# A hybrid decoder trunk on one core: the first projection cut into column groups, and the order of the first pass

## The chip, the cores and the metric
The program runs on one core of one Trainium2 chip. A core has TensorE (PE in the profile; PEld is its weight load), VectorE (DVE), ScalarE (ACT), GpSimd (POOL) and SyncE (SP), and 16 DMA engines that all issuing engines share. The metric is the device time of one execution in microseconds (us): the median over runs. The kernel before takes 1717.68 us (three runs, 1715.31 to 1717.69).

## The reference
The input x is 256 tokens by 1024, float32. Two layers follow, each of two halves:

```
h = rms_norm(x, norm_mix[layer])
z = h @ w_in[layer]                      # 1024 x 2564: ten groups of 256 columns, and 4 forget logits
fq, fk, fv, ff, dq, dk, dv, cq, ck, cv, su = jnp.split(z, SPLIT_POINTS, axis=-1)
fox_o  = forgetting_attention(rms_norm(fq), rms_norm(fk), fv, ff + b_forget)
dil_o  = dilated_attention(rms_norm(dq), rms_norm(dk), dv, rel_bias)
diff_o = diff_attention(rms_norm(cq), rms_norm(ck), cv, rel_bias, lam, ...)   # p[0] - lam * p[1]
s5_o   = s5_mixer(su, ...)                                    # complex diagonal scan over time, GLU
x = x + concat([fox_o, dil_o, diff_o, s5_o]) @ w_out[layer]
x = x + peer(rms_norm(x, norm_ffn[layer]), peer_wq, peer_keys, peer_u, peer_v)
```

peer is the retrieval: each token's 8 heads pick 16 of 16384 experts by product keys, so 128 rows of 1024 floats from table_u and 128 from table_v for each token; gelu of the dot products with the u rows, times a softmaxed gate, weighs the v rows.

## The kernel before
**Passes.** A pass n is one block of 128 tokens (a partition for each) in one layer: four passes, n = 0 and 1 the two blocks of layer 0, n = 2 and 3 those of layer 1. A pass has a mixing part (projection, four kinds of heads, output projection), a search (queries, scores, best 16, ids) and a gather (128 slots; for each one indirect DMA of a row per token from table_u, L1252, and one from table_v, L1257, into rings of eight buffers, ring_u and ring_v). The gather of pass n runs beside the mixing and the search of pass n + 1. Only the mixing and the search of pass 0 have no gather beside them; that stretch is called the opening here.

**Order.** Every engine runs its instructions in program order. plan_steps (L126) returns one list of steps (name, pass, part), and each engine walks it (walk, L330) and emits its own instructions of every step; semaphores join the engines. So the list sets the order on each engine, and a step's wait on one engine holds back all that stands later in the list on that engine. The DMAs of SP are a list of their own in the sync block (L348 to L418).

**The opening's list (L164).** First "lines" (bias rows of the relative positions: a small matmul with one-hot buckets, L1014, copied out by ACT, L432, stored to DRAM as lines, spread by a DMA into toep, and loaded skewed as bias, L383 to L394); then "rows 0" (x transposed, L995, and scaled into hT, L464 and L674), "square 0", "phases 0", "tables 0", "phases 1", "mean 0", "tables 1". The S5 tables are made here for both layers: phases n (DVE, L604) builds an angle for each state and time and reduces it; tables n (ACT, L434: two Sin of 128 by 1024 after a table load; DVE, L617: cosine from half angles, input matrices bx); turned n (PE, L1003, four transposes; DVE, L659, copy out). Those of layer 1 are stored to DRAM by SP (L406) and come back in pass 2.

**The projection.** "project k" (L1016) takes the k-th 128 of the 1024 inputs against all 2564 columns: six matmuls into six PSUM banks (BANK_CUTS, L50). Its weights are chunks of 1.28 MB in five slots of W (win); all six banks finish with chunk 7. For pass 0 SP issues chunks 0 to 4 at the start, then waits for lines_copied, stores lines, waits for lines_out, issues toep, and only then chunks 5 to 7. "z" (L472, L706) copies the banks to zq (queries, S5 input su, forget logits ff) and zkv (keys, values), scaled.

**The heads (middle, L130).** "s5 in", "bu" (input matmuls, L1050), "turn back" (L760), "scan" (L777) and "turn on" (L785) are the S5 mixer; "qk sums" and "qk scale" (L715, L733) normalise all queries and keys; "keys k" transposes q and k of one kind (differential, forgetting, dilated in turn); "logits", "softmax", "differ", "weights", "heads" are the attention. Head groups 0 and 1 are differential, 2 is forgetting (logits 4 and 5), 3 is dilated (logits 6 and 7). Then "co sums", "y", "gate rows", "glu", "gated", "mixed rows", "out" (L1182), "rows 1", "gain", "query 0" (L1194) and "mean 1", and in the last list of L166 "score 0", "best 0", "pairs 0", "ids 0" (L920), which releases the first gathers; "query 1" to "query 3" stand between them.

Of the kernel before, what the change touches and what calls it, by code (L numbers as in the profile page):

```python
# [8 lines left out]
ALU = mybir.AluOpType  # L9
# [34 lines left out]
IN_ORDER = [0, 4, 7, 10, 3, 1, 5, 8, 2, 6, 9]  # L44
# [5 lines left out]
BANK_CUTS = [0, 512, 1024, 1412, 1796, 2180, IN_W]  # L50
# [75 lines left out]
def plan_steps():  # L126
# [29 lines left out]
    def do(names, n):  # L156
# [43 lines left out]
def trunk(nc, x_in, w_in, w_out, row_in, gain_ffn, s5_in, glu_w, peer_wq, keys_t, table_u, table_v,  # L200
          rel_bias, const_in, bucket_in, out):
    ctx = ExitStack()
    with ctx:
# [38 lines left out]

        T = W[:, 0:8192]
# [20 lines left out]
        sq = T[:, 4096:5632]  # L264
# [84 lines left out]
        def _(sp):  # L349
            sp.dma_start(line, bucket_in).then_inc(line_in, 16)  # L350
            sp.dma_start(tab, rel_bias).then_inc(line_in, 16)
            sp.dma_start(cst[:, :], const_in).then_inc(cst_in, 16)
            sp.dma_start(x[:, :, :], x_in.rearrange("(b p) d -> p b d", p=P)).then_inc(x_load, 16)
# [5 lines left out]
            for n in range(PASSES):  # L359
# [4 lines left out]
                for k in range(3):  # L364
                    load_chunk(n, k)
                    if n == 0 and k < DEPTH:
                        sp.dma_start(s5p[k], s5_in[k]).then_inc(s5_in_done[k], 16)
                if n:
                    sp.wait_ge(sc_used, 4 * n)
                for k in range(3, WIN_SLOTS):  # L370
                    load_chunk(n, k)
                if b == 0:
                    if layer:
# [982 lines left out]
```

## Time and profile before
| what | us |
|---|---|
| median of three runs | 1717.68 |
| the profiled execution | 1717.87 |
| its span, first to last instruction | 1716.1 |
| first gather issued | 164.52 |
| PE busy, of the span | 1454.1 (85%) |
| DVE busy | 1131.2 (66%) |
| ACT busy | 454.0 (26%) |
| POOL busy | 1101.2 (64%) |

The profile is one execution. Its rows of slices give the busy share of each engine in 40 equal parts of the span; the chain of waits goes back from the last instruction to what released it; the timeline lists instructions in order of time, with the idle time before one and what ended it; a table by windows gives busy time, granted TensorE clock (1.00 is 2.4 GHz, 0.50 is 1.2 GHz) and the DMA engines' busy share of a stretch. A float32 matmul stands in the trace as two records.

### The profile page before, as it was taken

The numbers are of one execution on the slowest core, as the hardware profiler recorded it, in microseconds if no ns is written. First come the engines' busy times: TensorE is split into PE (matmuls) and PEld (weight loads), VectorE is DVE, ScalarE is ACT, GpSimd is POOL, SyncE is SP. The second block draws the span as 40 slices with busy tenths as digits, with TensorE's granted clock in tenths as the row PEclk, the third lists the DMA queues.
The fourth block names the chain that finished last, engine by engine and source line by source line (L and its number), as shares of the span: only waits on it lengthen the run. The fifth ranks groups of instructions, "written<-read, shape, count | busy, mean of one in ns | idle before, by whom it ended". The sixth has DMA issues, their size and how long they took to land.

```text
span 1716.1 us, 15782 instructions
## 1 busy us (share of the span) xinstructions
PE 1454.1 (85%) x4750; PEld 775.9 (45%) x4750; DVE 1131.2 (66%) x2748; ACT 454.0 (26%) x1108; POOL 1101.2 (64%) x1028
## 2 busy tenths in 40 slices
PE   6689797998997599888998689999999867777777
PEld 3468344554474245444464244555456323233333
DVE  5844779875447687876547786886548985445543
ACT  2431224433212134343212122434222122111111
POOL 0001746777775655777775755777776777777775
PEclk9879898999999899999998899999999889999999
DMA  7713999999999999999999999999999999999998
GB/s 314 272 62 136 405 414 409 363 354 383 403 401 412 412 412 378 409 409 409 408 401 411 411 405 340 410 409 384 400 401 406 408 371 368 410 407 408 408 409 319
DMA packets 177915, 645.71 MB, mean 376 GB/s; under 512 B 17658, under 2 KB 19194, under 8 KB 172968
## 3 DMA queue, kind: packets, MB, share of 16 engines
q0 software_dynamic: 147456, 536.94, 79.8%
q1 hardware_dynamic: 30376, 107.78, 16.0%
q8 instruction: 39, 0.64, 0.2%
q14 instruction: 44, 0.36, 0.1%
HBM read 642.01 MB, written 4.73 MB: 377 GB/s over the span
## 4 chain that ended last, share of the span: by engine, by line
PE 29%; DMA 24%; POOL 20%; DVE 13%; issue 12%; ACT 2%; SPq 0%; POOLq 0%; DVEq 0%
DMA ring_u<-table_u,ids 18%; PE ps L1230 18%; POOL ring_v L1257 10%; POOL ring_u L1252 10%; PE ps L1027 5%; DVE ring_u L955 4%; DMA ring_v<-table_v,ids 3%; PE ps L1190 2%; DMA lines<-ring_u 1%; DMA W<-w_in 1%; ACT diag L582 1%; ACT acts L573 1%; PE ps L1095 1%; DVE W L934 0%; DVE W L936 0%
## 5 line engine op out<-in xcount | busy, mean ns | idle before, releaser
L1230 PE MATMUL ps<-ring_v,diag 128*128 128x512 f32 x2048 | 976.2, 631 | 208.2 <-ACT diag L582 160.2
L955 DVE CUSTOM_DVE_ANT_0 ring_u<-ring_u,h 128x1024 f32<-128x1024 f32 x512 | 616.3, 1225 | 381.0 <-DMA ring_u<-table_u,ids 305.3
L1252 POOL DMA_INDIRECT ring_u<-table_u,ids x512 | 549.5, 1073 | 330.6 <-DVE ids L941 164.1
L1230 PEld LDWEIGHTS ps<-ring_v,diag 128*128 128x128 f32 x2048 | 400.9, 201 | 738.4 <-issue 642.9
L1257 POOL DMA_INDIRECT ring_v<-table_v,ids x512 | 551.5, 1077 | 269.8 <-PE ps L1230 157.9
L573 ACT ACTIVATE acts<-dots,small 128x4 f32<-128x4 f32 x128 | 38.0, 297 | 994.8 <-DVE dots L955 974.4
L582 ACT ACTIVATE diag<-cst,weights 128x128 f32<-128x128 f32 x512 | 163.5, 390 | 29.4 <-DVE weights L964 29.4
L1027 PE MATMUL ps<-W,hT 128*128 128x384 f32 (+2 forms) x384 | 143.6, 533 | 11.5 <-DMA W<-w_in 7.5
L1027 PEld LDWEIGHTS ps<-W,hT 128*128 128x128 f32 x384 | 74.1, 194 | 80.5 <-issue 36.9
L1204 PE MATMUL ps<-hT,W 128*128 128x128 f32 x896 | 102.5, 276 | 1.5 <-DMA W<-peer_wq 1.5
L1204 PEld LDWEIGHTS ps<-hT,W 128*128 128x128 f32 x896 | 101.3, 192 | 3.4 <-issue 3.2
L573 ACT ACT_TABLE_LOAD x42 | 53.9, 1283 | 21.3 <-issue 17.6
L1190 PE MATMUL ps<-W,hT 128*128 128x512 f32 x128 | 58.8, 610 | 0.8 <-DVE hT L869 0.8
L964 DVE TENSOR_TENSOR weights<-acts,gates 128x4 f32<-128x4 f32 x128 | 20.9, 163 | 53.3 <-ACT acts L573 53.3
L955 DVE DVE_READ_ACCUMULATOR2_ANT dots<- 128x1 f32 x512 | 42.1, 82 | 0.0
L1095 PE MATMUL ps<-W 128*128 128x256 f32 (+1 forms) x128 | 34.7, 356 | 7.3 <-ACT W L518 5.4
L1190 PEld LDWEIGHTS ps<-W,hT 128*128 128x128 f32 x128 | 24.8, 197 | 30.5 <-issue 29.3
L518 ACT ACTIVATE W<-ps,small 128x128 f32<-128x128 f32 (+1 forms) x64 | 26.0, 419 | 15.8 <-DVE small L805 15.7
L1095 PEld LDWEIGHTS ps<-W 128*128 128x128 f32 x128 | 23.9, 214 | 13.2 <-issue 10.1
L804 DVE TENSOR_REDUCE small<-ps 128x4 f32<-128x512 f32 (+1 forms) x16 | 15.2, 953 | 18.1 <-PE ps L1102 10.1
L1105 PE MATMUL ps<-bias,cst 128*128 128x128 f32 (+1 forms) x96 | 25.8, 355 | 0.0
L934 DVE TENSOR_TENSOR W<-W,cst 128x512 f32<-128x512 f32 x32 | 22.2, 694 | 1.1
(245 smaller groups left out, 1036.3 us busy)
## 6 DMA issues: line engine op xcount, KB each, us to landing
W<-w_in SPq DMA_DIRECT2D x32, 1282.0 KB, 12.2
W<-peer_wq SPq DMA_DIRECT2D x14, 2048.0 KB, 20.8
W<-w_out SPq DMA_DIRECT2D x4, 4096.0 KB, 21.5
ring_u<-table_u,ids POOLq DMA_INDIRECT x512, 10.5
ring_v<-table_v,ids POOLq DMA_INDIRECT x512, 10.4
ring_u<-peer_wq SPq DMA_DIRECT2D x2, 2048.0 KB, 15.1
W<-keys_t SPq DMA_DIRECT2D x4, 1024.0 KB, 8.8
toep<-lines SPq DMA_DIRECT2D x1, 2048.0 KB
```

The source lines that it names most:

```text
L518: a.activation(pbuf[:, i, 0:nk], lg[:, i * nk:(i + 1) * nk], ACT.Exp, bias=small[:, 72 + i:73 + i], accum_out=small[:, 80 + i:81 + i]).the ...
L573: a.activation(acts[:, g * RING_G:(g + 1) * RING_G], dots[:, g * RING_G:(g + 1) * RING_G], ACT.Gelu_apprx_tanh, scale=ffn_rstd[n % NB]).th ...
L582: a.activation(diag[:, s, :], ident, ACT.Copy, scale=weights[:, s:s + 1]).then_inc(diag_ready, 1)
L955: v.tensor_tensor_reduce(ring_u[:, s, :], ring_u[:, s, :], h[:, b, :], 1.0, 0.0, ALU.mult, ALU.add, dots[:, s:s + 1]).then_inc(dots_done, 1)
L1027: mm = pe.matmul(ps[:, 2 + i, 0:c1 - c0], hT[:, k, :], win[:, slot, c0:c1], start=(k == 0), stop=(k == KC - 1))
L1095: pe.matmul(dst, q, k, start=True, stop=False)
L1105: mm = pe.matmul(dst, ident, bias[:, t, SEQ - nk:SEQ], start=False, stop=True)
L1190: mm = pe.matmul(ps[:, 2 + c, :], hT[:, k, :], wout_v[:, k, c * 512:(c + 1) * 512], start=(k == 0), stop=(k == KC - 1))
L1204: mm = pe.matmul(ps[:, 6 + q % 2, i * P:(i + 1) * P], wq_at(n, q)[:, k, i * P:(i + 1) * P], hT[:, k, :], start=(k == 0), stop=(k == KC - 1))
L1230: mm = pe.matmul(ps[:, c, :], diag[:, s, :], ring_v[:, s, c * 512:(c + 1) * 512], start=(k == 0), stop=(k == SLOTS - 1), skip_group_check= ...
L1252: gp.indirect_dma_start(ring_u[:, k % RING, :], None, table_u, bass.IndirectOffsetOnAxis(ap=ids[:, b, k:k + 1], axis=0)).then_inc(u_in[k % ...
L1257: gp.indirect_dma_start(ring_v[:, k % RING, :], None, table_v, bass.IndirectOffsetOnAxis(ap=ids[:, b, k:k + 1], axis=0)).then_inc(v_in[k % ...
```

## The change
Only the opening (pass 0) is rebuilt; the other passes change in the order of z's columns (IN_ORDER), in how the same 2564 columns are cut over the six banks, and in which engine copies which bank out.

- **Column groups.** The columns are reordered: group 0 is cq, su, ck, cv (1024 columns), group 1 is fk, fv, fq, ff (772), group 2 is dk, dv, dq (768). For pass 0 each group's weights (all 1024 inputs) are held whole: group 0 in W, group 1 in ring_u, group 2 in ring_v. Step "columns i" (i from 0 to 11) is the i % 4-th quarter of the inputs (two 128-blocks, two banks each) of group i // 4.
- **Order of the opening.** Group 0 is projected first; "z" is split in three; "qk sums" and "qk scale" are split by kind of head; columns 4 to 11 stand between the steps of the differential heads and S5. "turn on 0" and "turn on 1" now stand before "qk scale 1".
- **Layer 1's S5 tables.** "phases 1" moves from the front to behind "gated", "tables 1" and "turned 1" to between "query 0" and "score 0"; the store to DRAM (s5_dram) moves behind the loads of the late query weights.
- **SP.** x is loaded in two halves, the first ahead of the constants; then layer 0's S5 parameters, group 0 in four loads of 1 MB and row; then lines, the wait for it, toep (384 wide, not 512), group 1 in two loads, the wait for toep, bias, group 2 in two loads, and the rest.

```diff
-BANK_CUTS = [0, 512, 1024, 1412, 1796, 2180, IN_W]
+BANK_CUTS = [0, 512, 1024, 1536, 1796, 2308, IN_W]
+FIRST_CUTS = (0, 1024, 1796, IN_W)
@@ plan_steps
-    first = [["lines"], ["rows 0", "square 0", "phases 0", "tables 0", "phases 1", "mean 0", "tables 1"]] + project + \
-        [["row", "z", "turned 0", "turned 1"]] + middle + \
-        [["score 0", "best 0", "pairs 0", "query 1", "score 1", "ids 0", "query 2", "score 2", "query 3", "score 3"]]
+    first = [["lines", "rows 0", "square 0", "mean 0", "phases 0", "tables 0"],
+             ["columns 0", "columns 1", "columns 2", "columns 3", "z 0", "row"],
+             ["columns 4", "s5 in", "lam", "qk sums 1", "columns 5", "turned 0", "bu", "qk scale 2"],
+             ["keys 0", "turn back 0", "columns 6", "logits 0", "softmax 0", "turn back 1"],
+             ["columns 7", "z 1", "logits 2", "differ 0", "scan 0"],
+             ["weights 0", "columns 8", "softmax 1", "scan 1", "qk sums 2"],
+             ["heads 0", "columns 9", "differ 1", "qk scale 3", "turn on 0"],
+             ["weights 1", "keys 1", "columns 10", "logits 4", "columns 11", "logits 5", "softmax 2", "z 2", "qk sums 3", "turn on 1"],
+             ["weights 2", "heads 1", "inverse 2", "qk scale 1"],
+             ["keys 2", "heads 2", "logits 6", "co sums"]] + middle[10:14] + \
+        [["out 0", "gated", "phases 1"], ["mixed rows 1", "out 1", "out 2", "rows 1", "square 1", "gain"],
+         ["query 0", "tables 1", "turned 1", "mean 1"],
+         ["score 0", "best 0", "pairs 0", "query 1", "score 1", "ids 0", "query 2", "score 2", "query 3", "score 3"]]
@@ PE
+            def first_columns(n, i):
+                group, part = i // 4, i % 4
+                if i == 0:
+                    pe.wait_ge(rows_dve, 1)
+                    pe.wait_ge(rows_act, 4)
+                elif i == 4:
+                    pe.wait_ge(lines_copied, 1)
+                elif i == 8:
+                    pe.wait_ge(z_dve, 3)
+                    pe.wait_ge(z_act, 2)
+                if group == 0:
+                    pe.wait_ge(first_in[part], 16)
+                elif part % 2 == 0:
+                    pe.wait_ge(first_in[2 + 2 * group + part // 2], 16)
+                for k in range(2 * part, 2 * part + 2):
+                    for bank in range(2 * group, 2 * group + 2):
+                        c0, c1 = BANK_CUTS[bank:bank + 2]
+                        a0 = c0 - FIRST_CUTS[group]
+                        mm = pe.matmul(ps[:, z_bank(0, bank), 0:c1 - c0], hT[:, k, :], first_at[group][:, k, a0:a0 + c1 - c0],
+                                       start=(k == 0), stop=(k == KC - 1))
+                        if k == KC - 1:
+                            mm.then_inc(z_ps, 1)
@@ SP
+            for k in range(4):
+                load_columns(0, slice(2 * k, 2 * k + 2), k)
+            sp.dma_start(row[:, :], row_in[0].partition_broadcast(P)).then_inc(row_load, 16)
+            sp.wait_ge(lines_copied, 1)
+            sp.dma_start(lines, line_sb).then_inc(lines_out, 16)
+            sp.wait_ge(lines_out, 16)
+            spread = bass.AP(lines.tensor, 0, [[512, 2 * NH], [0, P], [1, TOEP_W]])
+            sp.dma_start(toep, spread).then_inc(toep_out, 16)
+            for k in range(2):
+                load_columns(1, slice(4 * k, 4 * k + 4), 4 + k)
+            sp.wait_ge(toep_out, 16)
+            for i in range(2 * NH):
+                skew = bass.AP(toep.tensor, i * P * TOEP_W + P - 1, [[TOEP_W - 1, P], [1, SEQ]])
+                sp.dma_start(bias[:, i, :], skew).then_inc(bias_in, 16)
+            for k in range(2):
+                load_columns(2, slice(4 * k, 4 * k + 4), 6 + k)
```

## Rows read from the trace of the kernel before
**Rows 1.** Table by windows: the opening, and all that follows it.
```profile
core 0: us, PE busy (x) PEld busy (x) DVE busy (x) ACT busy (x) POOL busy (x), PEclk, DMA share, GB/s
0.00:164.52 164.52, 123.82 (x581) 89.02 (x582) 97.27 (x265) 50.47 (x108) 0.20 (x5) 0.88 0.52 195
164.52:1716.10 1551.58, 1330.31 (x4171) 686.84 (x4169) 1033.88 (x2483) 403.52 (x1000) 1100.98 (x1024) 0.95 1.01 396
```
**Rows 2.** DMA issues of the first 12 us: KB each, median us from issue to landing.
```profile
x<-x_in SPq DMA_DIRECT2D x1, 1024.0 KB, 8.0
...
cst<-const_in SPq DMA_DIRECT2D x1, 347.0 KB, 3.9
```
**Rows 3.** Timeline, PE to 62 us: start, duration, engine, line, operation.
```profile
9.93 1.86 PE L1014 MATMUL ps<-ring_u 34*8 34x512 f32 x2 [9.93 <-DMA x<-x_in]
11.72 1.97 PE L995 MATMUL ps<-cst,x 128*128 128x128 f32 x8
15.03 23.55 PE L1027 MATMUL ps<-W,hT 128*128 128x512 f32 x60 [1.34 <-DVE hT L674]
46.11 14.77 PE L1027 MATMUL ps<-W,hT 128*128 128x512 f32 x36 [7.54 <-DMA W<-w_in]
```
**Rows 4.** Timeline of SP's issues of lines, toep and bias.
```profile
12.44 0.30 SPq L383 DMA_DIRECT2D lines<-ring_u  x1
...
29.37 0.77 SPq L386 DMA_DIRECT2D toep<-lines  x1
...
43.01 3.86 SPq L394 DMA_DIRECT2D bias<-toep  x8
```
**Rows 5.** Table by windows: toep alone, early heads, forgetting logits.
```profile
32.00:34.00 2.00, 2.00 (x8) 1.18 (x7) 1.79 (x7) 0.00 (x0) 0.00 (x0) 1.00 0.52 204
72.00:75.00 3.00, 2.37 (x11) 2.38 (x12) 3.00 (x4) 1.86 (x3) 0.00 (x0) 0.50 0.68 274
86.50:91.90 5.40, 5.37 (x33) 5.40 (x34) 4.11 (x14) 0.38 (x1) 0.00 (x0) 0.68 0.01 3
```
**Rows 6.** Timeline of the S5 tables: layer 0's first and last, then layer 1's.
```profile
16.16 0.17 DVE L610 TENSOR_TENSOR small<-small,ring_v 128x8 f32<-128x8 f32 x1 [1.64 <-ACT small L426]
...
35.21 0.29 DVE L657 TENSOR_SCALAR s5t<-ring_v 128x256 f32<-128x256 f32 x1
...
44.54 1.28 ACT L437 ACT_TABLE_LOAD   x1
45.83 1.06 ACT L437 ACTIVATE ring_v<-ring_v 128x1024 f32<-128x1024 f32 x1
...
46.80 1.04 ACT L438 ACTIVATE ring_v<-ring_v 128x1024 f32<-128x1024 f32 x1
...
47.87 1.23 DVE L624 TENSOR_TENSOR ring_v<-ring_v 128x1024 f32<-128x1024 f32 x1 [3.58 <-ACT ring_v L438]
...
55.84 0.29 DVE L655 TENSOR_SCALAR h<-h,cst 128x128 f32<-128x128 f32 x1
```
**Rows 7.** Timeline of the heads: S5 input, softmaxes, scale, turn on, heads 2.
```profile
63.65 3.84 PE L1050 MATMUL ps<-W,s5t 128*128 128x128 f32 x32 [1.66 <-ACT W L486]
...
76.45 0.69 DVE L804 TENSOR_REDUCE small<-ps 128x4 f32<-128x512 f32 x1 [0.58 <-PE ps L1105]
...
90.39 0.42 DVE L757 TENSOR_TENSOR zkv<-zkv,row 128x256 f32<-128x256 f32 x1
...
93.10 1.22 DVE L788 TENSOR_TENSOR W<-s5t,W 128x1024 f32<-128x1024 f32 x1
...
96.58 1.48 PE L1142 MATMUL ps<-zkv,W 128*128 128x64 f32 x8 [0.74 <-ACT W L528]
...
102.77 0.66 DVE L804 TENSOR_REDUCE small<-ps 128x4 f32<-128x512 f32 x1
...
104.40 0.37 ACT L518 ACTIVATE W<-ps,small 128x128 f32<-128x128 f32 x1
```
**Rows 8.** Timeline of the search: from the end of query 0 to the first gather.
```profile
144.96 0.60 ACT L558 ACTIVATE W<-ps 128x512 f32<-128x512 f32 x1 [7.01 <-PE ps L1204]
...
145.70 1.13 PE L1214 MATMUL ps<-W 128*128 128x128 f32 x8 [0.78 <-ACT W L558]
...
146.87 0.89 DVE L882 MAX8 W<-ps 128x8 f32<-128x128 f32 x4 [7.57 <-PE ps L1214]
...
164.52 1.07 POOL L1252 DMA_INDIRECT ring_u<-table_u,ids  x1 [164.07 <-DVE ids L941]
```

More of the change, by code:

```diff
@@ L299, in trunk @@
         win_in = [sem(f"win_in{k}") for k in range(WIN_SLOTS)]
+        first_in = [sem(f"first_in{k}") for k in range(KC)]
         wq_in = [sem(f"wq_in{k}") for k in range(2)]
+        wq_early_in = [sem(f"wq_early_in{k}") for k in range(2)]
         row_load, s5_load, glu_load, ffn_load, wout_load, keys_load = (
@@ L363, in _ @@
                     sp.wait_ge(h_ready, n)
[L364 to L368, printed above, removed]
+                    for k in range(3):
+                        load_chunk(n, k)
                     sp.wait_ge(sc_used, 4 * n)
[L370 to L373, printed above, removed]
+                    for k in range(3, WIN_SLOTS):
+                        load_chunk(n, k)
+                    if b == 0:
                         sp.wait_ge(mixed_ready, n)
-                    sp.dma_start(row[:, :], row_in[layer].partition_broadcast(P)).then_inc(row_load, 16)
-                    if layer:
+                        sp.dma_start(row[:, :], row_in[layer].partition_broadcast(P)).then_inc(row_load, 16)
                         sp.wait_ge(s5_out, 16 * layer)
@@ L436, in tables @@
                 a.wait_ge(s5_ang, 2 * n + 2)
-                a.activation(sinT, ang, ACT.Sin).then_inc(s5_sin, 1)
-                a.activation(cosT, ang, ACT.Sin, scale=0.5).then_inc(s5_sin, 1)
+                a.activation(sinT, angs[n], ACT.Sin).then_inc(s5_sin, 1)
+                a.activation(cosT, angs[n], ACT.Sin, scale=0.5).then_inc(s5_sin, 1)
             def square(n, i):
@@ L474, in z_out @@
                 a.wait_ge(rstd, 2 * n + 1)
-                for bank, dst in ((1, zq[:, 512:1024]), (3, zkv[:, b, 384:768]), (4, zkv[:, b, 768:1152]), (5, zkv[:, b, 1152:1536])):
+                kv = zkv[:, b, :].rearrange("p (s k) -> p s k", s=2)
+                for bank, dst in ((1, kv[:, :, 512:768]), (2, kv[:, :, 0:256]), (4, kv[:, :, 256:512]), (5, zq[:, 256:512])):
+                    if n == 0 and bank // 2 != i:
+                        continue
                     a.wait_ge(z_ps, 6 * n + bank + 1)
-                    c0, c1 = BANK_CUTS[bank:bank + 2]
-                    a.activation(dst, ps[:, 2 + bank, 0:c1 - c0], ACT.Copy, scale=mix_rstd).then_inc(z_act, 1)
+                    src = ps[:, z_bank(n, bank), 0:BANK_CUTS[bank + 1] - BANK_CUTS[bank]]
+                    a.activation(dst, src if bank == 5 else by(src, 256), ACT.Copy, scale=mix_rstd).then_inc(z_act, 1)
             def s5_inputs(n, i):
@@ L731, in qk_sums @@
-                v.reciprocal(small[:, 96:128], small[:, 96:128]).then_inc(qk_inv, 1)
+                done = z_counts(n, (None, 0, 1, 2)[i])
+                v.wait_ge(z_dve, done[0])
+                v.wait_ge(z_act, done[1])
+                if i in (0, 2):
+                    v.tensor_tensor(f, zq[:, FF:FF + NH], row[:, R_BF:R_BF + NH], ALU.add).then_inc(f_bias, 1)
+                c0, c1 = ((0, 768), (512, 768), (0, 256), (256, 512))[i]
+                s2 = sq_first if i else sq
+                step.free(v.tensor_tensor(s2[:, 0, 0:c1 - c0], zq[:, c0:c1], zq[:, c0:c1], ALU.mult))
@@ L1232, in add_rows @@
                     mm.then_inc(v_used, 1)
-            walk({"lines": lines_out, "turned": turned, "rows": rows, "project": project, "s5 in": s5_inputs, "bu": bu, "keys": keys,
+            walk({"lines": lines_out, "turned": turned, "rows": rows, "project": project,
+                  "columns": first_columns, "s5 in": s5_inputs, "bu": bu, "keys": keys,
                   "logits": logits, "weights": head_weights, "heads": heads, "y": s5_y, "gate rows": gate_rows, "glu": glu_out,
```

160 lines of the change are left out of this document (90 added, 70 removed).

## The prediction
> **What bounds the kernel now.** I read the row of slices first, then the table by windows. From the first gather on, the DMA engines are busy all the time (share 1.01, 396 GB/s, for 1551.6 us); before it they are busy half the time (0.52) [rows 1]. The chain of waits names the gathers' landings and the products of the v rows over and over in the second stretch. The bytes of that stretch are untouched by the change, and the new bank cuts hold the same 2564 columns, so I leave its 1551.6 us as they are, give or take 2 us. What counts is the time of the first gather, 164.52, released by the first ids [rows 8]; a microsecond there is a microsecond of the kernel. The profiled execution took 1717.87 us for a span of 1716.1, and is 0.2 us over the median of the runs; I sum against 1717.87.
>
> Then the timeline of the opening. It has three parts. To 61 us PE projects: five chunks, an idle 7.5 us for a weight chunk, three chunks [rows 3]. To 105 us DVE leads. From 117 to 145 us PE leads (out, query 0), and from 146.87 DVE finds the ids. The change rebuilds the first two parts and puts work of 21 us (phases 1, tables 1) out of the first into the third. So two sums: how much earlier query 0 ends, and what the moved tables cost behind it.
>
> **Front.** PE starts when x and constants are in: 9.93. The queue's first 1.44 MB had landed then, and the first 0.41 MB (to the constants) 3.9 us after issue at 1.45, so 5.35 [rows 2, 3] (the bytes are from the code). Now it needs 0.93 MB; between the two points that is 7.6 (bounds 5.4 and 9.9). Lines, transposes and hT keep their 5.1 us (9.93 to 15.03): columns 0 starts at 12.7. Group 0 is 8192 columns of 1024-input work; a chunk is 2564, and the two rows of projection give (23.55 - 14.77) / 2 = 4.39 us a chunk, and 14.77 - 3 x 4.39 = 1.6 us lost at a start after idling [rows 3]. So 3.2 x 4.39 + 1.6 = 15.6, out at 28.3.
>
> **Group 1's data.** SP still stands at the wait for lines. Before, lines landed at 29.37 behind 9.66 MB; the queue moves 0.4 MB/us, and now 5.85 MB stand ahead, so 29.4 - 3.8 / 0.4 = 19.9. toep then runs alone at 204 GB/s, share 0.52: half of the engines carry it [rows 5]. It took 13.6 us (29.37 to 43.01) for 2.1 MB [rows 4]; 1.57 MB take 7.7 + 3.4 = 11, to 31. Group 1's first load (1.58 MB) has half of its bytes queued behind toep on those engines: 0.79 MB at 0.2 MB/us is 3.9. Checked on before: chunk 5, 0.64 MB behind toep, 3.1 us, gives 46.1, and PE restarted at 46.11. So columns 4 can start at 34.8 (bounds 31, toep off the path, and 38, toep no faster for its narrower rows). PE idles 28.3 to 34.8, almost the old 7.5 us, and "s5 in" is queued behind columns 4 on PE.
>
> **DVE meanwhile.** phases 0 and tables 0 ran 16.16 to 35.5 [rows 6]. They begin 2.3 us sooner by the data and 1.7 later by mean 0, now ahead of them with two table loads: 36 for the end. z 0, row, qk sums 1 are 4 us: 40. PE: columns 4 is 1544 of 2564 columns, 2.64 us, + 1.6 for the cold start, 39.0; s5 in 0.4; columns 5 to 42.1; turned 0 and its copy 1.4; bu 3.84 [rows 7]: 47.4. Hence PE, not DVE, is late here. keys 0 1.0, columns 6 2.64, logits 0 about 2.2 (1.8 to 3.5 with the clock): softmax 0 on DVE at 53.3.
>
> **Where DVE leads.** From softmax 0 to the end of a qk scale DVE took 76.45 to 90.81 = 14.4 us without a gap [rows 7]. The same row of steps stands here (softmax 0, turn back 1, differ 0, scan 0, softmax 1, scan 1, heads 0, differ 1, qk scale 3), plus z 1 0.6, the first half of the split sums 2.1, the forget scalars 0.6: 17.7, so 71.0. PE puts columns 7 to 9 beside it at no cost (7.9 us in 17).
>
> **Where PE leads again.** keys 1, which needs that scale, stands before columns 10, logits 4, columns 11, logits 5, and softmax 2 needs them all. keys 1 1.0; two column steps 5.3; logits 4 and 5, 32 records, took 5.4 at clock 0.68 [rows 5], so 3.6 at full clock and 6.9 at half, I take 3.6 as the columns lie between; 1.6 for the start after idling: 11.5, to 82.5. DVE has only turn on 0 (3.7, three of 1.22 [rows 7]) for it. Then in a row: softmax 2 0.9, its four exps 1.5, z 2 on ACT 1.1 (behind the exps), qk sums 3 2.0, turn on 1 4.0, heads 1 and inverse 0.5, qk scale 1 1.6: 11.6, to 94.1. Before, that scale had ended at 90.81: the early start is eaten. But the turn on (8.1 us of DVE from 93.10) is now done. keys 2 0.8, ACT's copies 1.3, heads 2 1.3 (1.48 before), logits 6 and 7 half of the forgetting ones' products, 1.8 to 3.5, I take 3.3 (cold), softmax 3 0.9: dilated exps at 101.8 against 104.40. y 0, now tight before weights 3, gives back 0.4. Query 0 ends 2.2 us earlier. Bounds: 5 us later (all PE steps at half clock from 71 on, and the later toep), and 16 earlier (all of DVE's stalls between 36 and 94 gone, since its work there is 41 us of 58).
>
> **phases 1** on DVE (about 8.5 us, as 16.16 to the sines of layer 0) lies beside out 0 to out 2 (16 us of PE): nothing. If out were shorter than it, x would wait for the difference.
>
> **tables 1 behind query 0.** ACT runs in order; its part of query 0, the copy of the queries, waits for PE's last product and stands before the two Sin. Let Q be that end, 144.92 before. Copy 0.04 + 0.60; table load 1.28; Sin, 45.83 to 47.84, 2.0 [rows 6, 8]: Q + 3.95. DVE from its first product to bx: 47.87 to 56.13, 8.3 [rows 6]: Q + 12.25. turned 1 on PE stands before score 0, four transposes, 0.7 to 0.85: Q + 13.1. score 0, its 8 records 1.13 at full clock [rows 8], near 1.97 after 12 us of idle PE (the transposes at the start, 8 records too [rows 3]): Q + 15.1. DVE's copy and mean 1 are done by then. best 0 began at 146.87 = Q + 1.95: 13.1 late. Bounds 12.3 and 13.6; value 12.8. Nothing hides it: DVE, ACT and PE each wait for one another here. Queued behind the waiting transposes on PE: score 0, query 1 to 3; behind the Sin on ACT: mean 1 and the exps of ids 0. The tables' store, 1.5 MB, 9.7 us in before's trace, starts at Q + 14.8 and the gathers, which wait for it too, at Q + 32: hidden.
>
> Here the trace and a rule part. A table load took 1.28 us and the Sin began 0.01 us after it [rows 6]. The Trainium skill (ScalarE: Activation LUTs, What ACT_TABLE_LOAD costs) adds a drain of about 1380 ns to each switch; by that the exposed switch would make it 1.4 us later, 1729.9. I go by the row.
>
> **Sum.** 164.52 - 2.2 + 12.8 = 175.1; 1717.87 + 10.6 = 1728.5.
>
> **Rivals.**
> A. DVE packed: PE's columns fall wholly into gaps, query 0 ends 16 us earlier, and the first gather is at 164.52 - 16 + 12.8 = 161.3: 1714.7, faster. It decides as soon as the front gains over 12.8. For it: DVE starts 21 us sooner. Against it: softmax 2 needs columns 10 and 11 on PE. 7 in 100.
> B. The tables do hide (Sin before the copy of the queries, or PE free to score): 1715.7, or up to 5 us more if part is exposed. Against it stands the order of the list. 4 in 100.
> C. Half clock. With only small products between waits PE was granted 0.50 at 72 to 75 us [rows 5]. If columns 4 to 11 (eight steps of 2.64) ran so, each takes 2.6 more; those on the path (4, 5, 6, 10, 11) make 13, less the 3.2 of cold starts already counted: 1738. Against it: each is a dense block. 10 in 100. The Trainium skill (TensorE: Matmul & The Clock Gate, A second HAM failure mode: psum-queue depth-cycling) describes such a case, short idles between bursts that keep throwing the clock back; this trace shows the low clock only among small products.
> D. The front gains 7 to 12.8 (toep early, no stall at softmax 2): within 1718 to 1723. 11 in 100.
>
> **How the numbers follow.** The forecast, front between -3 and +7 of gain, has 68 in 100: 1723.5 to 1734. The range adds most of D and part of C: 1717 to 1736. Faster than before by over 0.2% (3.4 us, about what can be told from no change): A and B, 8 in 100; within it: D's lower part and the rest of B, 8; slower 84.
>
> **What would show it.** Columns 4 near 35 behind a PE gap of 6 us; qk scale 1 ending near 94; a gap of 12 us on PE between query 0 and turned 1 with Sin inside; best 0 about 15 us behind query 0's end; first gather near 175; the rest 1551 us. I am wrong if query 0 ends before 133, or if the Sin starts before query 0 is out, or if the gathers' stretch changes by more than 3 us.

## The result, and the profile after

The changed kernel takes 1728.95 us (median of ten runs, 1727.25 to 1733.16), the kernel before 1717.69 us (ten runs): a ratio of 1.0067, 95% interval 1.0054 to 1.0080, slower by 11.3 us. The forecast was 1728.5.

The profiled execution of the changed kernel took 1732.64 us for a span of 1730.8, so it is 3.7 us above its median; the readings below say where that matters. The table by windows, cut at the first gather, stands against [rows 1] (span, then PE, PEld, DVE, ACT and POOL busy with their counts, granted clock, DMA share, GB/s):

```profile
0.00:176.41 176.41, 124.62 (x579) 88.53 (x580) 98.12 (x273) 54.77 (x113) 0.20 (x4) 0.84 0.48 179
176.41:1730.80 1554.39, 1334.73 (x4174) 687.42 (x4172) 1032.60 (x2483) 403.63 (x1000) 1105.89 (x1024) 0.95 1.00 395
```

The first gather went from 164.52 to 176.41. The rest went from 1551.6 to 1554.4 us, and in the other kernels below it lay between 1548.7 and 1556.2, whatever their opening was: that difference is not the change's.

The timeline of PE in the opening, the place of [rows 3]. The gap before columns 4 (line 1097 out of ring_u) is the old one, 8.02 us and ended by a weight load; "s5 in" (L1122) stands behind it:

```profile
7.38 1.87 PE L1076 MATMUL ps<-ring_u 34*8 34x512 f32 x2 [7.38 <-DMA cst<-const_in]
...
12.49 15.63 PE L1097 MATMUL ps<-W,hT 128*128 128x512 f32 x32 [1.35 <-ACT hT L511]
36.14 4.61 PE L1097 MATMUL ps<-ring_u,hT 128*128 128x512 f32 x8 [8.02 <-DMA ring_u<-w_in]
40.59 0.38 PE L1122 MATMUL ps<-cst,zq 128*128 128x128 f32 x2
...
71.73 3.81 PE L1097 MATMUL ps<-ring_v,hT 128*128 128x512 f32 x8
...
93.18 0.69 PE L1153 MATMUL ps<-cst,zkv 128*128 128x128 f32 x2 [7.04 <-DVE zkv L816]
...
134.49 9.04 PE L1292 MATMUL ps<-hT,ring_u 128*128 128x128 f32 x64
155.91 1.11 PE L1070 MATMUL ps<-cst,ring_v 128*128 128x128 f32 x4 [12.38 <-DVE ring_v L707]
156.81 1.91 PE L1302 MATMUL ps<-W 128*128 128x128 f32 x8
```

The last three lines are the loss: between query 0 and the transposes of "turned 1" PE idles 12.38 us. ACT's timeline shows the Sin inside that gap, behind the copy of the queries (L611), and the table load of 1.28 us ahead of them:

```profile
143.57 0.60 ACT L611 ACTIVATE W<-ps 128x512 f32<-128x512 f32 x1 [8.64 <-PE ps L1292]
144.18 1.28 ACT L484 ACT_TABLE_LOAD   x1
145.47 1.06 ACT L484 ACTIVATE ring_v<-ring_v 128x1024 f32<-128x1024 f32 x1
```

DVE's timeline of softmaxes 0, 2 and 3 (L863) and of what follows, against [rows 7, 8]:

```profile
53.54 0.69 DVE L863 TENSOR_REDUCE small<-ps 128x4 f32<-128x512 f32 x1
...
81.79 0.69 DVE L863 TENSOR_REDUCE small<-ps 128x4 f32<-128x512 f32 x1 [7.38 <-PE ps L1187]
...
101.09 0.69 DVE L863 TENSOR_REDUCE small<-ps 128x4 f32<-128x512 f32 x1 [1.82 <-PE ps L1190]
...
130.28 1.22 DVE L934 TENSOR_TENSOR x<-x,ps 128x1024 f32<-128x1024 f32 x1 [6.67 <-PE ps L1275]
...
147.58 1.23 DVE L676 TENSOR_TENSOR ring_v<-ring_v 128x1024 f32<-128x1024 f32 x1 [11.69 <-ACT ring_v L485]
...
158.77 0.89 DVE L941 MAX8 W<-ps 128x8 f32<-128x128 f32 x4 [0.69 <-PE ps L1302]
```

Softmax 0 comes 22.9 us earlier than before, softmax 2 10.5 us (it began at 92.30 before), softmax 3 1.7 us, the end of query 0 1.4 us. The head start runs off inside the heads, in two places. Between softmax 0 and softmax 2 it loses 12.4 us, and DVE waits 7.38 of them for softmax 2. Between softmax 2 and softmax 3 it loses 8.8 us: there DVE waits for "z 2", does its sums and "turn on 1" (4.0 us) and only then the scale of the dilated heads, for which PE idles 7.04 us (the line at 93.18); before, that scale was done ahead of softmax 2. The search sees of the head start only what is left at query 0's end.

### The profile page after: what moved, and what is told of

Read it like the earlier page. It is cut to its first block, busy times and chain, and to the rows that moved or that the text cites. A ratio compares the mean times of both kernels' runs of the same rounds, so it can differ in the third digit from the quotient of the medians.

```text
span 1730.8 us, 15803 instructions
## 1 busy us (share of the span) xinstructions
PE 1459.3 (84%) x4750; PEld 776.0 (45%) x4750; DVE 1130.7 (65%) x2756; ACT 458.4 (26%) x1113; POOL 1106.1 (64%) x1028
## 4 chain that ended last, share of the span: by engine, by line
PE 28%; POOL 27%; DMA 22%; issue 13%; DVE 8%; ACT 2%; SPq 0%; POOLq 0%; DVEq 0%
DMA ring_u<-table_u,ids 17%; PE ps L1318 17%; POOL ring_u L1341 14%; POOL ring_v L1346 13%; PE ps L1112 4%; DMA ring_v<-table_v,ids 3%; PE ps L1275 2%; DVE ring_u L1014 1%; PE ps L1292 1%; PE ps L1097 1%; DMA ring_u<-w_in 1%; ACT diag L635 1%; DVE W L840 1%; DMA lines<-ring_u 1%; ACT acts L626 1%
## 5 line engine op out<-in xcount | busy, mean ns | idle before, releaser
L1112 PE MATMUL ps<-W,hT 128*128 128x512 f32 (+2 forms) x288 | 105.2, 522 | 2.7 <-DVE hT L726 2.7
L1112 PEld LDWEIGHTS ps<-W,hT 128*128 128x128 f32 x288 | 54.6, 190 | 55.4 <-issue 50.2
L1275 PEld LDWEIGHTS ps<-W,hT 128*128 128x128 f32 x128 | 24.7, 197 | 30.8 <-issue 29.6
L863 DVE TENSOR_REDUCE small<-ps 128x4 f32<-128x512 f32 (+1 forms) x16 | 15.3, 955 | 25.4 <-PE ps L1187 14.2
L1190 PE MATMUL ps<-bias,cst 128*128 128x128 f32 (+1 forms) x96 | 24.5, 339 | 0.0
L1227 PEld LDWEIGHTS ps<-zkv,W 128*128 128x128 f32 x144 | 20.2, 211 | 6.0 <-issue 6.0
## 6 DMA issues: line engine op xcount, KB each, us to landing
W<-w_in SPq DMA_DIRECT2D x4, 1024.0 KB, 11.5
```

The costliest lines, as they stand in the source:

```text
L1112: mm = pe.matmul(ps[:, 2 + i, 0:c1 - c0], hT[:, k, :], win[:, slot, c0:c1], start=(k == 0), stop=(k == KC - 1))
L1190: mm = pe.matmul(dst, ident, bias[:, t, SEQ - nk:SEQ], start=False, stop=True)
L1275: mm = pe.matmul(ps[:, 2 + c, :], hT[:, k, :], wout_v[:, k, c * 512:(c + 1) * 512], start=(k == 0), stop=(k == KC - 1))
```

## The experiments

Times are medians; each ratio is to the kernel before, run beside it on the same chip. "Q to gather" is from the start of ACT's copy of query 0's output to the first gather in the profiled run.

| kernel | us (runs) | ratio, 95% | softmax 0 / 2 / 3 begin | Q to gather | first gather |
|---|---|---|---|---|---|
| before | 1717.69 (10) | 1 | 76.45 / 92.30 / 102.77 | 19.6 | 164.52 |
| after | 1728.95 (10) | 1.0067, 1.0054 to 1.0080 | 53.54 / 81.79 / 101.09 | 32.8 | 176.41 |
| e1 | 1719.56 (10) | 1.0000, 0.9980 to 1.0020 | 51.96 / 80.05 / 99.35 | 25.2 | 165.41 |
| e2 | 1715.01 (10) | 0.9984, 0.9972 to 0.9997 | 52.33 / 80.46 / 99.75 | 19.6 | 160.15 |
| e3 | 1727.10 (6) | 1.0075, 1.0045 to 1.0104 | 73.94 / 89.22 / 99.69 | 32.8 | 174.43 |
| e4 | 1723.30 (6) | 1.0021, 1.0004 to 1.0038 | 52.79 / 76.74 / 96.03 | 32.8 | 170.94 |
| e5 | 1726.00 (10) | 1.0040, 1.0018 to 1.0062 | 51.24 / 79.98 / 99.27 | 32.8 | 171.67 |
| e6 | 1732.61 (1) | none | 52.78 / 81.09 / 100.38 | 32.8 | 175.69 |
| e7 | 1715.74 (12) | 0.9970, 0.9953 to 0.9987 | 52.60 / 81.09 / 100.38 | 20.2 | 163.02 |
| e11 (e7 again) | 1712.46 (12) | 0.9957, 0.9939 to 0.9974 | 53.32 / 82.21 / 101.49 | 20.2 | 161.23 |
| e9 | 1716.45 (12) | 0.9991, 0.9971 to 1.0010 | 74.14 / 89.43 / 99.90 | 20.2 | 161.90 |
| e8 | 1708.92 (6) | 0.9929, 0.9905 to 0.9953 | 50.37 / 74.30 / 93.60 | 20.2 | 157.64 |
| e10 | 1705.64 (6) | 0.9905, 0.9879 to 0.9932 | 50.66 / 74.60 / 89.39 | 20.2 | 150.60 |

The table also shows how much single executions differ. Up to softmax 0, after, e1, e2, e4, e7 and e11 have the same steps in the same order, and softmax 0 lies between 51.96 and 53.54.

**Are the moved tables the whole loss?** One kernel moves them a place, one leaves them out, and a third adds them to the kernel before.

e1, "tables 1" one place forward, so that the Sin stand ahead of ACT's copy of the queries:

```diff
-         ["query 0", "tables 1", "turned 1", "mean 1"],
+         ["tables 1", "query 0", "turned 1", "mean 1"],
```

> One step of the changed kernel's list moves: tables 1 stands before query 0 instead of behind it, so that ScalarE does its two Sin before it waits for the query products. Theory (the loss is ScalarE's place behind query 0): Sin at 135 us, done at 138.3, DVE has bx ready at 146.6, score 0 starts near 147.4 instead of 156.8, best 0 near 149.3 instead of 158.8, first gather 167 instead of 176.4; the kernel near 1719.6, a ratio to before of 1.001. Rival (DVE's 8.3 us of table work is what counts, wherever it stands): first gather stays within 2 us of 176, the kernel at 1727 to 1729.

Timeline of PE in e1, behind query 0:

```profile
132.74 7.41 PE L1292 MATMUL ps<-hT,ring_u 128*128 128x128 f32 x64
144.92 1.11 PE L1070 MATMUL ps<-cst,ring_v 128*128 128x128 f32 x4 [4.76 <-DVE ring_v L707]
```

One place in the list takes 7.6 us off PE's gap (12.38 to 4.76) and off the time from Q to the gather (32.8 to 25.2). The ratio falls by 0.0067, 11.5 us, with intervals that leave 7 to 16. What is left of the gap is DVE's 8.3 us of tables, which now begin inside query 0 but outlast it.

e2, layer 1 without tables of its own (left out here: the edits by which layer 1 reads layer 0's tables and magnitudes, so this kernel leaves a part of the computation out):

```diff
-        [["out 0", "gated", "phases 1"], ...
+        [["out 0", "gated"], ...
-         ["query 0", "tables 1", "turned 1", "mean 1"],
+         ["query 0", "mean 1"],
```

> The changed kernel without phases 1, tables 1 and turned 1: layer 1 uses layer 0's S5 tables and magnitudes, so that part of the computation is left out. Theory (front gains about 2.5 us, the moved tables cost 13): best 0 starts 2 us behind the end of query 0, first gather at 163.1, the kernel near 1715.6, a ratio to before of 0.999. Rival 1 (the front itself lost time, and the tables are partly hidden): first gather above 168, the kernel above 1721. Rival 2 (phases 1 also holds back out): then out 2 and query 0 end earlier than in the changed kernel by over 1 us too, and the kernel is below 1714.

Q to gather is 19.6 us again, exactly as before the change, so the tables' whole price behind query 0 is 32.84 - 19.56 = 13.3 us. And with the front as changed and no tables at all the kernel is 0.16% (interval 0.03 to 0.28) faster than before: 2.7 us (0.5 to 4.8), all that the front gains. The profiled first gather is 3 us earlier than expected, as softmax 0 already is 1.2 us earlier than in after and query 0 took about 7.4 us for after's 9.04. DVE's wait for the output projection shows where "phases 1" lay. This is e2's; after's is the line at 130.28 above, with 6.67:

```profile
128.94 1.22 DVE L934 TENSOR_TENSOR x<-x,ps 128x1024 f32<-128x1024 f32 x1 [16.01 <-PE ps L1275]
```

phases 1 fills 9.3 of those 16.0 us and costs nothing.

e3, the kernel before, with only "phases 1", "tables 1", "turned 1" and their store put where the change puts them (the store's edit is left out):

```diff
-    first = [["lines"], ["rows 0", "square 0", "phases 0", "tables 0", "phases 1", "mean 0", "tables 1"]] + project + \
-        [["row", "z", "turned 0", "turned 1"]] + middle + \
+    first = [["lines"], ["rows 0", "square 0", "phases 0", "tables 0", "mean 0"]] + project + \
+        [["row", "z", "turned 0"]] + middle[:14] + \
+        [["out 0", "gated", "phases 1"], ["mixed rows 1", "out 1", "out 2", "rows 1", "square 1", "gain"],
+         ["query 0", "tables 1", "turned 1", "mean 1"]] + \
```

> The kernel before with only the other half of the change: phases 1 behind gated, tables 1 and turned 1 between query 0 and score 0, their store behind the late query weights; the projection, its loads and the order of the heads are those of before. Theory (projection ends by its weights and TensorE, not by DVE, so that taking 21 us from DVE there brings at most 1 us, and the tables cost 13.1 behind query 0): the projection still ends near 61, first gather 176.5 to 177.7, the kernel 1729 to 1731, a ratio of 1.007. Rival (the moved tables are not what costs; the column groups are): first gather within 2 us of 164.5, the kernel at 1716 to 1719.

PE's timeline of e3, query 0 and "turned 1":

```profile
132.52 9.04 PE L1206 MATMUL ps<-hT,ring_u 128*128 128x128 f32 x64
153.92 1.11 PE L1010 MATMUL ps<-cst,h 128*128 128x128 f32 x4 [12.37 <-DVE h L657]
```

The gap is the changed kernel's to 0.01 us (12.37), and the ratio, 1.0075, cannot be told from the changed kernel's 1.0067. The loss needs no column group. It also says something of the groups that the forecast had not separated: in e3 softmax 0 is at 73.94, 20 us behind after's, and softmax 3 at 99.69, no later than after's 101.09. Five executions of the changed front (after, e1, e2, e7, e11) have softmax 3 between 99.35 and 101.49, and e9, the other kernel with before's front less the tables, has it at 99.90. So the column groups, ordered as in the change, show no gain there. Of the 3.1 us by which e3's softmax 3 leads before's, 1.7 are the start: e3's projection begins at 13.34, before's at 15.03, with the same loads ahead. About 1.4 us are left for the tables leaving the front. The same start is most of why the first gather (174.43) and the median lie 2 us under what was expected.

**Where does the head start go?** e4 puts "columns 10" and "columns 11" ahead, out of the stretch between DVE's scale of the forgetting heads and softmax 2:

```diff
-             ["heads 0", "columns 9", "differ 1", ...
-             ["weights 1", "keys 1", "columns 10", "logits 4", "columns 11", "logits 5", ...
+             ["heads 0", "columns 9", "columns 10", "differ 1", ...
+             ["weights 1", "columns 11", "keys 1", "logits 4", "logits 5", ...
```

> The changed kernel with columns 10 before weights 1 (into the 3.8 us for which TensorE idles there) and columns 11 between weights 1 and keys 1, instead of both between keys 1 and logits 5. Theory (softmax 2 waits for TensorE's queue, 7.4 us of idle DVE): softmax 2 starts near 77.6 instead of 81.8, qk scale 1 ends 89 instead of 93.1, first gather 172 instead of 176.4, the kernel near 1725. Rival (the data of the last group or DVE's serial work limit): softmax 2 moves by under 1 us and the kernel stays at 1728 to 1729.

DVE's timeline in e4:

```profile
76.74 0.69 DVE L863 TENSOR_REDUCE small<-ps 128x4 f32<-128x512 f32 x1 [3.07 <-PE ps L1187]
```

DVE's wait for softmax 2 falls from 7.38 to 3.07 us and softmax 2 comes 5.1 us earlier, of which 0.8 was there at softmax 0 and 4.3 are the edit's; 5.1 us are still there at softmax 3, and the ratio falls by 0.0046 (7.9 us, the intervals leave 4 to 12).

e10, made from e8 below (its diff is against e8), moves the four calls of "turn on 1" (4 us of DVE) from ahead of "qk scale 1" to behind it:

```diff
-             ... "z 2", "qk sums 3", "turn on 1"],
-             ["weights 2", "heads 1", "inverse 2", "qk scale 1"],
+             ... "z 2", "qk sums 3"],
+             ["weights 2", "heads 1", "inverse 2", "qk scale 1", "turn on 1"],
```

> e8_all with turn on 1 behind qk scale 1, not before it. In e8_all DVE sits idle for over 6 us between qk scale 1 (85.6) and softmax 3 (93.6), while turn on 1's 4.0 us stand ahead of qk scale 1, on which keys 2, heads 2 and the dilated logits wait. Theory: qk scale 1 ends at 81.6, softmax 3 at 89.6, y 0 still behind logits 7, first gather 153.6 instead of 157.6, the kernel near 1705, ratio 0.991. Rival (heads 2's copy on DVE then waits behind turn on 1, or the S5 output gets late): less than 1.5 us of gain, 1707 to 1709.

DVE's timeline in e10: the scale's last multiply and the turn on behind it, then softmax 3:

```profile
81.52 0.42 DVE L816 TENSOR_TENSOR zkv<-zkv,row 128x256 f32<-128x256 f32 x1
81.97 1.22 DVE L851 TENSOR_TENSOR W<-s5t,W 128x1024 f32<-128x1024 f32 x1
...
89.39 0.69 DVE L863 TENSOR_REDUCE small<-ps 128x4 f32<-128x512 f32 x1 [1.31 <-PE ps L1190]
```

Softmax 3 comes 4.2 us earlier than in e8 (93.60) and 11.7 earlier than in after, because "keys 2" waits for the scale and for no turn on. The profiled first gather comes 7.0 us earlier than e8's, but 2.2 of these are TensorE's clock in the output projection (7.59 us for its first twelve records in e8, 5.42 in e10; see the last section). The medians differ by 3.3 us, and the intervals of the two ratios overlap, so of e10 over e8 only the place in the timeline is shown.

**The weights of group 1.** toep's eight outermost rows kept it at a DMA share of 0.52 [rows 5]. The Trainium skill (DMA: Bandwidth & Descriptors, Rules for kernel authors) says that a slowest dimension of less than 16 confines a DMA to that many engines; by that, half of the 16, which the row agrees with. e5 spreads toep with the 128 partitions outermost:

```diff
-            spread = bass.AP(lines.tensor, 0, [[512, 2 * NH], [0, P], [1, TOEP_W]])
-            sp.dma_start(toep, spread).then_inc(toep_out, 16)
+            spread = bass.AP(lines.tensor, 0, [[0, P], [512, 2 * NH], [1, TOEP_W]])
+            sp.dma_start(toep.rearrange("a p n -> p a n"), spread).then_inc(toep_out, 16)
```

> The changed kernel with toep's spread written with its 128 copies outermost and the 8 lines within, not the other way round: the same bytes and the same places. Theory (half of the DMA engines carried toep because its outermost dimension is 8; group 1's weights wait behind it on those engines): DMA share near 1.0 while toep runs alone instead of 0.52, toep landed near 27.6 instead of 31.3, columns 4 starts at 31.5 to 32 instead of 35 to 36. From there DVE's z 0 (36.7) holds s5 in, so softmax 0 comes at 49.8 instead of 53.5 and the first gather 3 to 3.8 us earlier, ratio to before 1.005. Rival (DRAM to DRAM copies run at half share however they are cut, or small rows limit): share stays near 0.5, columns 4 stays at 35 to 36, no gain.

Windows of after and then of e5. The last line of each is the time from toep's issue to bias's; the lines above it are stretches of 1 us in which every packet is under 2 KB, so of toep's rows (1536 bytes) and not of group 1's (3088):

```profile
22.30:23.30 1.00, 1.00 (x4) 0.44 (x3) 0.97 (x2) 0.00 (x0) 0.00 (x0) 1.00 0.53 201
20.30:31.30 11.00, 7.82 (x19) 3.17 (x17) 8.38 (x18) 3.98 (x4) 0.00 (x0) 1.00 0.80 257
```

```profile
22.50:23.50 1.00, 1.00 (x4) 0.47 (x3) 0.97 (x2) 0.00 (x0) 0.00 (x0) 1.00 1.02 369
24.50:25.50 1.00, 1.00 (x3) 0.38 (x2) 0.00 (x0) 1.00 (x2) 0.00 (x0) 1.00 0.25 94
19.50:28.10 8.60, 7.51 (x18) 3.04 (x16) 6.36 (x7) 2.98 (x4) 0.00 (x0) 1.00 0.64 220
```

PE's timeline of e5, columns 4, "s5 in" and query 0:

```profile
32.87 5.48 PE L1097 MATMUL ps<-ring_u,hT 128*128 128x512 f32 x8 [5.86 <-DMA ring_u<-w_in]
38.15 0.52 PE L1122 MATMUL ps<-cst,zq 128*128 128x128 f32 x2
...
129.77 9.04 PE L1292 MATMUL ps<-hT,ring_u 128*128 128x128 f32 x64
```

e6 brings the data in another way, the first half of group 1 ahead of lines:

```diff
+            load_columns(1, slice(0, 4), 4)
             sp.dma_start(row[:, :], row_in[0].partition_broadcast(P)).then_inc(row_load, 16)
             sp.wait_ge(lines_copied, 1)
...
-            for k in range(2):
-                load_columns(1, slice(4 * k, 4 * k + 4), 4 + k)
+            load_columns(1, slice(4, 8), 5)
```

> The changed kernel with the first half of group 1 loaded ahead of row, lines and toep. Theory (columns 4 waits for its data only, and z 0 on DVE is next): columns 4 follows columns 3 without a gap at 28, s5 in waits for z 0 until 36.8, softmax 0 at 49.8 to 50.5; toep and bias land 4 us later, bias still before logits 0 at 48. Rival (the bias is then late): logits 0 waits for bias and softmax 0 stays at 53 or later.

PE's timeline of e6, columns 4, "s5 in" and columns 5:

```profile
29.51 2.76 PE L1097 MATMUL ps<-ring_u,hT 128*128 128x512 f32 x8
37.17 0.66 PE L1122 MATMUL ps<-cst,zq 128*128 128x128 f32 x2 [4.90 <-DVE zq L765]
37.62 5.19 PE L1097 MATMUL ps<-ring_u,hT 128*128 128x512 f32 x8
```

The new order of toep's dimensions does what was expected of it: the share went from 0.53 to 1.02 and the rate from 201 to 369 GB/s. The whole stretch shrinks only from 11.0 to 8.6 us: in e5 the share falls off again, to 0.25 at 24.5 to 25.5, while toep's rows are still the only ones that move. Why, no run shows. Both expectations missed in size. Columns 4 were expected at 31.5 to 32 in e5 and at 28 in e6 and started at 32.87 and 29.51; softmax 0 was expected at 49.8 to 50.5 and came at 51.24 and 52.78. In e6 DVE is in the way: it comes to "z 0" (L765) only at 36.27 (35.0 to 36.3 in all these kernels), so "s5 in" waits 4.90 us for it. And the eight records behind PE's idle time took 5.48 us in e5 and 5.19 in e6; at full clock they take 2.76.

What e5's edit is worth in the opening shows only over several executions. The three kernels with it (e5, e8, e10) start columns 4 at 32.46 to 32.87 and softmax 0 at 50.37 to 51.24; the six with after's toep start them at 34.68 to 36.14 and at 51.96 to 53.54. The means lie 2.5 us apart at columns 4 and 2.0 at softmax 0. e6's softmax 0, 52.78, lies among the six. e5's ratio is 0.0027 below after's (4.6 us, intervals overlap), so a small gain of the whole kernel is likely and not shown; e6 had one run.

**Tables without a wait.** e7 splits the two Sin from "tables" as a step "sines 1" beside "out 2", where ACT is idle, puts DVE's part ahead of query 0, and "turned 1" behind "best 0" (left out: the same split for layer 0, "sines 0" right ahead of "tables 0"):

```diff
-         ... "out 1", "out 2", "rows 1", "square 1", "gain"],
-         ["query 0", "tables 1", "turned 1", "mean 1"],
-         ["score 0", "best 0", ...
+         ... "out 1", "sines 1", "out 2", "rows 1", "square 1", "gain"],
+         ["tables 1", "query 0", "mean 1"],
+         ["score 0", "best 0", "turned 1", ...
```

> The changed kernel with the two Sin of layer 1 as a step of their own behind mixed rows 1 (beside out 2), DVE's tables 1 between gain and mean 1, and turned 1 behind score 0 on TensorE and behind best 0 on DVE. Theory (DVE's 8.8 us then lie beside query 0, and nothing stands between query 0 and score 0): from the end of query 0 to the first gather 19.6 to 21 us instead of 32.9, the first gather near 162.5, the kernel 1715 to 1717, ratio 0.999. Rival (the store of layer 1's tables, 9.7 us, now ends last, or DVE is not done): the stretch is 23 us or more, the kernel above 1719.

The timeline of DVE in e7: the tables begin as soon as h is out, run beside query 0, and best 0 waits 0.36 us:

```profile
133.97 1.22 DVE L733 TENSOR_TENSOR h<-x,ps 128x1024 f32<-128x1024 f32 x1 [1.29 <-PE ps L1061]
135.22 1.23 DVE L676 TENSOR_TENSOR ring_v<-ring_v 128x1024 f32<-128x1024 f32 x1
...
144.78 0.89 DVE L941 MAX8 W<-ps 128x8 f32<-128x128 f32 x4 [0.36 <-PE ps L1302]
```

Of the 13.3 us, 12.7 are gone (Q to gather 20.15). e9 is e3 with these two placements, so the kernel before with the tables well placed; e11 is e7 once more beside it. The diff is e9 against e3:

```diff
-        [... "out 1", "out 2", ...], ["query 0", "tables 1", "turned 1", "mean 1"]] + \
-        [["score 0", "best 0", ...
+        [... "out 1", "sines 1", "out 2", ...], ["tables 1", "query 0", "mean 1"]] + \
+        [["score 0", "best 0", "turned 1", ...
```

> The kernel before with layer 1's S5 tables where e7_sines_early has them (phases 1 behind gated, the Sin beside out 2, tables 1 beside query 0, turned 1 behind best 0), and its own projection and order of heads. Theory (the column groups bring only 2 to 3 us; what e7 has over before is mostly the moved tables): from the end of query 0 to the first gather 20.2 us as in e7, first gather 161.7 to 164, the kernel 1714 to 1717, within 2 us of e7. Rival (the column groups carry e7's gain): first gather at 165 or later and the kernel at 1718 or above.

> The kernel of e7_sines_early a second time, on the chip and in the rounds of e9_before_sines, to hold the two side by side: 1715 to 1717 by either theory, first gather 161.5 to 163.5.

e9 and e11 differ in the column groups alone. Their ratios, 0.9991 and 0.9957, have intervals that overlap; with e7's 0.9970 the difference is 0.0027, 4.7 us, and anything from 1 to 9 is left; e3 against after, the same comparison with the tables badly placed, gives 1.4 us and leaves -4 to 7. The profiled first gathers show nothing at all: 161.90 (e9) against 161.23 and 163.02 (e11, e7). So the groups, ordered as in the change, are worth a few microseconds at most (9 by these intervals), and how many stays open. Both expectations missed here: e11 was expected at 1715 to 1717 and took 1712.46, and e9, expected within 2 us of e7's kernel, lies 4.0 us above e11.

e8 is e7, e4 and e5 in one:

> All of them: Sin beside out 2 and tables 1 beside query 0, columns 10 and 11 ahead of keys 1, toep over all DMA engines. Theory: the gains add, 12 to 13 + 4.1 + 3.5 us against the changed kernel: first gather near 155, the kernel 1708 to 1710, ratio to before 0.995. Rival (DVE's own work limits by then, 41 us between z 0 and qk scale 1): the last two give less than 4 together and the kernel is at 1712 to 1715.

1708.92 us, ratio 0.9929; with e10's edit 1705.64 us, 0.9905 (0.9879 to 0.9932), the fastest here: faster than before by 0.7 to 1.2%. Against e9, the kernel before with the tables well placed, e8 is 0.0062 lower and e10 0.0086, both beyond their intervals. So the front pays once columns 10 and 11 and the turn on are out of the path. How much of that is the groups' is not separated: both kernels also have e5's toep, whose old form held back before's weights too [rows 3, 4], and no run gave the kernel before that edit alone. e10 is the version that I would keep.

## Why the prediction was right, step by step

- **The rest of the span.** Said to stay at 1551.6, give or take 2; 1554.4 in the profiled run, 2.8 us more and so outside the 2. The other kernels, with the same work in that stretch, lie between 1548.7 and 1556.2, so the 2 were too narrow for single executions. The profiled run lies 3.7 us over its median; its sum must not be read as the change's.
- **Start.** PE at 7.6 said, 7.38 measured; columns 0 at 12.7 and 12.49; 15.6 and 15.63 us long. But the 2.3 us of gain were read from one run of before: e3 and e9, with before's queue unchanged in that place, start the projection at 13.34 and 13.38, not at 15.03 [rows 3]; the changed queue starts it between 11.58 and 12.83 in ten executions. About 1 us is the change's, the rest is how that one run of before fell.
- **Group 1's data.** toep said to be issued at 19.9 (measured 20.26) and landed at 31 (31.31), columns 4 at 34.8 (36.14): 1.3 us late, and 4.61 us long for 4.2. The 5.85 MB counted ahead of it are too few: in the unit of the 9.66 the loads issued ahead of lines make 6.1, which by the same rate gives 20.5.
- **DVE to 54 us.** z 0 said at 36 (measured 35.94), softmax 0 at 53.3 (53.54). PE was late, as said.
- **Heads.** qk scale 3 said to end at 71.0 (measured 70.8). Softmax 2 at 82.5 (81.79, behind 7.38 us of waiting); columns 10 took 3.81 us, 1.06 more than at full clock, where 1.6 was counted. The scale of the dilated heads said to end at 94.1 (93.1), softmax 3's exps to begin at 101.8 (102.02). The row of steps that eats the head start was the right one: e4 and e10 take from it just what they remove (4.3 and 4.2 us).
- **phases 1.** Hidden, shown by e2.
- **End of query 0.** Said 142.7, measured 143.53. Here a term was missing: in the profiled run query 0 took 9.04 us, in that of before 7.41. At the same length the front would have gained 3.0 us.
- **tables 1 behind query 0.** 12.8 us said, bounds 12.3 and 13.6; 13.3 in after, e3 and e4. The chain of rows had given 13.1, and no reason was stated for going below it; the chain was the better value. The Sin began 0.01 us after its table load ended, at 145.47, as [rows 6] had it. The Trainium skill (ScalarE: Activation LUTs, What ACT_TABLE_LOAD costs) adds about 1380 ns of drain to each switch; no such time stands in this chain.
- **Rivals.** A (DVE packed, front 16 us) did not occur, and e10 shows what it needed: three edits of the front, for 11.7 us at softmax 3 and an end of query 0 that lies 14.5 us before before's. B (the tables hide) failed on the order in the list, and e1 and e7 show how near it was. C (half clock at every column step) occurred in part: 4.61 and 3.81 us for columns 4 and 10, the others at 2.75 to 2.80. D had its stall at softmax 2. C's sentence that before's trace shows the low clock only among small products was a wrong reading: the first records of the projection's second part (46.11 in [rows 3]) and of the output projection, dense blocks behind idle time or small products, had 0.50 too, which is what the 1.6 us of cold start stood for. Windows of before:

```profile
46.00:48.00 2.00, 1.89 (x3) 0.86 (x4) 0.14 (x1) 1.98 (x3) 0.00 (x0) 0.50 0.88 316
...
117.00:119.00 2.00, 1.88 (x3) 0.85 (x4) 0.40 (x2) 0.00 (x0) 0.00 (x0) 0.50 0.47 53
```

The mechanism was right: which wait exposes the tables, and where the front's head start goes. That the sum came out at 1728.5 for 1728.95 is in part luck. Its errors of a microsecond or two cancel: columns 4 came later than said and query 0's clock was not counted, the scale of the dilated heads was early and the median lies under the profiled run. And the front's 2.2 us rested on before's late start, and were hardly the groups': e3 reaches softmax 3 as early without them.

## What to carry to other kernels

When engines run in order, cost a moved step by everything that stands behind its first waiting instruction on each engine: here two Sin behind one copy of 0.60 us made three engines wait for one another for 13 us, and one place forward in the list gave back 7.6. A head start on one engine is worth what is left of it at the last step that needs all engines; follow it from join to join (23, 11, 2, 1 us here) before counting it, and find the step that nobody there needs yet (columns 10 and 11, the turn on). And measure the two halves of a change apart: as built, together they lose, and nearly all of the loss is the tables' half. The front with the rest of its steps reordered pays (e8, e10 against e9); well placed, the tables cost next to nothing (0.6 us from Q to the gather, e7 against e2).

## What the runs showed of the hardware that was not expected

TensorE's clock in two dense stretches of the opening came out in three ways. The first twelve records of the output projection and the 64 of query 0 took about 7.4 and 7.41 us (before, e1, e2, e4), 5.42 and 9.04 (e3, e5, e9, e10, e11), or 7.6 to 7.8 and 9.04 (after, e6, e7, e8): 14.5 to 16.9 us for the same work. It is not the code: e7 and e11 are one kernel. PE's timeline of before, then of e11, then of e7:

```profile
117.12 7.35 PE L1190 MATMUL ps<-W,hT 128*128 128x512 f32 x12 [0.78 <-DVE hT L869]
...
137.51 7.41 PE L1204 MATMUL ps<-hT,ring_u 128*128 128x128 f32 x64
```

```profile
113.53 5.42 PE L1275 MATMUL ps<-W,hT 128*128 128x512 f32 x12 [0.78 <-DVE hT L928]
...
132.00 9.04 PE L1292 MATMUL ps<-hT,ring_u 128*128 128x128 f32 x64
```

```profile
112.91 7.83 PE L1275 MATMUL ps<-W,hT 128*128 128x512 f32 x12 [0.78 <-DVE hT L928]
...
133.79 9.04 PE L1292 MATMUL ps<-hT,ring_u 128*128 128x128 f32 x64
```

Windows of after, over query 0's start and its rest:

```profile
134.50:137.50 3.00, 3.00 (x18) 3.00 (x18) 1.22 (x1) 0.43 (x2) 0.00 (x0) 0.63 1.06 400
137.50:143.50 6.00, 6.00 (x49) 5.84 (x47) 0.00 (x0) 0.00 (x0) 0.00 (x0) 0.90 0.96 351
```

The granted clock was 0.63 in the first 3 us, a mean of the two levels of 1.2 and 2.4 GHz, behind an idle of 1.31 us and 2.9 us of small products. In before, with the same idle and the same products ahead, the window 137.5 to 144.9 had 1.00. Up to 2.4 us of one profiled run's opening are this, and look like the edit's. What decides between the three no run here shows.

A dense block behind an idle PE costs more than at full clock, by an amount that changes from execution to execution. Columns 4 take 2.76 us at full clock (e6, where they follow columns 3 at once). Behind a wait for their weights of 6.3 to 8.0 us they took 4.30 to 5.49 in the six kernels with after's loads, behind 4.1 to 5.9 us of waiting 5.12 to 5.48 in e5, e8 and e10. The length of the wait does not order them. PE's timeline of e1, then of e11, whose steps are the same up to there:

```profile
34.87 4.30 PE L1097 MATMUL ps<-ring_u,hT 128*128 128x512 f32 x8 [6.30 <-DMA ring_u<-w_in]
```

```profile
34.68 5.49 PE L1097 MATMUL ps<-ring_u,hT 128*128 128x512 f32 x8 [6.34 <-DMA ring_u<-w_in]
```

Columns 4 in e5 ran at half clock throughout (the window below), and 2.4 of the 3.3 us by which they start before after's were left at "s5 in" (38.15 against 40.59), but the 0.9 us between is not shown to be the edit's:

```profile
33.00:38.00 5.00, 5.00 (x8) 2.59 (x9) 4.32 (x18) 0.20 (x1) 0.00 (x0) 0.50 1.06 383
```
